# Compressed attention scores dealt out between the steps of a projection unit, and one projection unit moved ahead of the compressed values

**Profiler page.** The page is one execution under the profiler, slowest core; times in us unless marked ns, Lnnn a source line. Parts: engine busy times, 40 slices in busy tenths (PEclk is TensorE's granted clock), DMA queues, the critical chain, the costliest instruction groups (busy, mean ns, idle before and its releaser), DMA issues.

```text
span 1559.1 us, 17830 instructions
## 1 busy us (share of the span) xinstructions
PE 1470.6 (94%) x6954; PEld 778.8 (50%) x6955; DVE 565.8 (36%) x861; ACT 162.6 (10%) x312; POOL 67.0 (4%) x84
## 2 busy tenths in 40 slices
PE   5899999999989989999999999999999999999994
PEld 2678886788554454434434444434434434434331
DVE  4663657666652262212212222212212212222146
ACT  1001202123310040000000000000000000000000
POOL 6900000000000000000000000000000000000000
PEclk9999999999989989999999999999999999999997
DMA  9999778669757666999999999999999999999993
GB/s 395 420 401 396 285 308 353 243 272 361 295 210 289 271 245 250 387 405 422 421 422 422 421 423 421 422 422 422 421 422 422 422 422 422 422 422 422 422 422 134
DMA packets 81307, 576.10 MB, mean 370 GB/s; under 512 B 10227, under 2 KB 10611, under 8 KB 11379
## 3 DMA queue, kind: packets, MB, share of 16 engines
q1 hardware_dynamic: 78480, 568.36, 88.8%
q10 hardware_dynamic: 2788, 7.21, 1.2%
HBM read 573.18 MB, written 2.10 MB: 369 GB/s over the span
## 4 chain that ended last, share of the span: by engine, by line
PE 74%; DMA 16%; DVE 4%; issue 1%; ACT 1%; SPq 0%; POOL 0%; DVEq 0%; POOLq 0%
PE ps L1362 24%; DMA ring<-in_w_down 15%; PE ps L974 10%; PE ps L1336 8%; PE ps L1388 7%; PE ps L1261 7%; PE ps L1327 6%; PE ps L1000 4%; PE ps L1098 1%; PE ps L1120 1%; PE ps L993 1%; PE ps L1155 1%; DMA ring<-in_w_mod 1%; PE ps L1109 1%; PE ps L983 0%
## 5 line engine op out<-in xcount | busy, mean ns | idle before, releaser
L1362 PE MATMUL ps<-ring,keyval 128*64 128x512 f32 x1384 | 383.6, 594 | 0.0
L1362 PEld LDWEIGHTS ps<-ring,keyval 128*64 128x64 f32 x1384 | 120.1, 137 | 200.7 <-issue 197.0
L974 PE MATMUL ps<-featT,ring 128*128 128x256 f32 x928 | 215.1, 387 | 5.2 <-DVE featT L1485 3.5
L1931 DVE TENSOR_SCALAR keyval<-ps,cols 128x128 f32<-128x128 f32 x256 | 87.4, 403 | 298.8 <-PE ps L1336 298.8
L1388 PE MATMUL ps<-ring,work 128*64 128x512 f32 x640 | 173.6, 601 | 23.0 <-DMA ring<-in_w_down 23.0
L974 PEld LDWEIGHTS ps<-featT,ring 128*128 128x128 f32 x928 | 176.9, 194 | 31.2 <-issue 4.7
L1913 DVE TENSOR_TENSOR featT<-featT,ps 128x512 f32<-128x512 f32 x112 | 75.6, 685 | 208.8 <-PE ps L1327 208.8
L1336 PEld LDWEIGHTS ps<-work,queryT 128*128 128x128 f32 x1024 | 124.4, 194 | 36.9 <-issue 36.9
L1336 PE MATMUL ps<-work,queryT 128*128 128x128 f32 x1024 | 128.0, 279 | 1.5 <-DVE work L1922 1.5
L1327 PE MATMUL ps<-keyval,work 128*128 128x512 f32 x240 | 120.0, 612 | 0.0
L1362 PE MATMUL ps<-bias,keyval 128*64 128x512 f32 x264 | 116.9, 595 | 0.0
(11 more groups left out here) (295 smaller groups left out, 1241.9 us busy)
## 6 DMA issues: line engine op xcount, KB each, us to landing
ring<-in_w_gate SPq DMA_DIRECT2D x92, 1024.0 KB, 20.8
ring<-in_w_up SPq DMA_DIRECT2D x81, 1024.0 KB, 21.6
ring<-in_w_down SPq DMA_DIRECT2D x80, 1024.0 KB, 19.2
ring<-in_w_ada SPq DMA_DIRECT2D x64, 1024.0 KB, 7.0
ring<-in_w_in SPq DMA_DIRECT2D x40, 1024.0 KB, 9.3
ring<-in_w_mod SPq DMA_DIRECT2D x32, 1024.0 KB, 13.5
bias<-in_w_down SPq DMA_DIRECT2D x31, 1024.0 KB, 18.5
g1b<-in_w_up SPq DMA_DIRECT2D x30, 1024.0 KB, 22.9
```

Source lines behind the costliest of these rows:

```text
L974: return mm(ps[:, b, half * SEQ:(half + 1) * SEQ], lhsT, featT[:, k, :], start=first and half == 0, stop=final, skip_group_check=True)
L1362: last = mm(ps[e * WIN:(e + 1) * WIN, m, :], x_pair[:, k, e * WIN:(e + 1) * WIN], slots[pair_slot(j + e, first)][:, kk * BN:(kk + 1) * BN] ...
L1931: ins = dve.tensor_scalar(x_pair[:, k, :], ps[:, 6 + b % 2, (k % 4) * P:(k % 4 + 1) * P], cols[:, 3, k:k + 1], cols[:, 2, k:k + 1], ALU.mu ...
```

**Timings so far.**

| what | value |
|---|---|
| median of 3 executions | 1563.64 us (1559.45 to 1563.78) |
| the profiled execution, its own time | 1561.08 us |
| its span in the trace | 1559.1 us |
| TensorE busy | 1470.6 us, 94% of the span |
| VectorE / ScalarE busy | 565.8 us / 162.6 us |
| data moved | 576.10 MB, mean 370 GB/s |
| compressed scores on TensorE (L1068) | 272.1 to 276.1 us of the span, 32 products |
| transpose of their probabilities (L1077) | from 284.2 us |
| compressed values (L1083) | from 286.0 us |

**Reference program.**

```python
def hybrid_mixer(h, w_in, ...):
    proj = h @ w_in                                   # 256 x 2048 @ 2048 x 5144
    ...
    k_cmp = compress_blocks(heads(kb_c), ...)         # 15 compressed keys, 2 key heads
    v_cmp = compress_blocks(heads(vb_c), ...)
    ...
    sc = jnp.einsum('bqgrd,bngd->bgrqn', qi, kc) * SCALE      # compressed scores
    pc = masked_softmax(sc - slope * dist_c, dist_c >= 0)
    o_c = jnp.einsum('bgrqn,bngd->bqgrd', pc, vc)             # compressed values
    ...
    o_b = g[..., 0:1] * o_cmp + g[..., 1:2] * o_slc + g[..., 2:3] * o_win
```

**Patch.** The 16 compressed score products are cut into four parts of four. Each part stands ahead of one of the four contraction steps of the projection unit that followed the scores, instead of all ahead of the unit. The list keeps the item cmp_s, where VectorE and ScalarE do the softmax. The next projection unit, which stood between the values of blocks 2 and 3, now stands between the transposes of block 3 and the compressed values. With it go the two conditioning units woven in behind it. The order of the weight loads stays the same.

```diff
         (3, ...
             + do("scores", 3) + w(1) + do("cmp_s", 0) + w(1)
-            + do("cmp_t", 0) + do("turn", 3) + do("cmp_o", 0) + do("cmp_o", 1)
-            + do("values", 2) + w(1) + do("values", 3) + do("scores", 4) + w(1)),
+            + do("cmp_t", 0) + do("turn", 3) + w(1) + do("cmp_o", 0) + do("cmp_o", 1)
+            + do("values", 2) + do("values", 3) + do("scores", 4) + w(1)),
...
+BESIDE_CMP = next(u for u in SCHEDULE[SCHEDULE.index(("cmp_s", 0, 0)):] if u[0] == "win")
...
-            def project(gi, i):
+            def project(gi, i, with_scores=False):
...
                 for kk in range(kn):
+                    if with_scores:
+                        cmp_scores(kk)
                     k = i * kn + kk
...
-            def cmp_scores():
-                small_bank("cmp_s", 0, 0)
-                for blk in range(TB):
-                    for h in range(HB):
-                        last = mm(ps[:, SMALL, (blk * HB + h) * 16:(blk * HB + h) * 16 + NCMP],
-                                  queryT[:, h // 4, 4 + h % 4, blk * P:(blk + 1) * P], kcmpT[:, 0:NCMP],
-                                  start=True, stop=True)
-                last.then_inc(cmp_s, 1)
+            def cmp_scores(part):
+
+                if part == 0:
+                    small_bank("cmp_s", 0, 0)
+                blk, h0 = part // 2, part % 2 * 4
+                for h in range(h0, h0 + 4):
+                    last = mm(ps[:, SMALL, (blk * HB + h) * 16:(blk * HB + h) * 16 + NCMP],
+                              queryT[:, h // 4, 4 + h % 4, blk * P:(blk + 1) * P], kcmpT[:, 0:NCMP],
+                              start=True, stop=True)
+                if part == 3:
+                    last.then_inc(cmp_s, 1)
...
-                    project(a, b)
+                    project(a, b, (kind, a, b) == BESIDE_CMP)
...
-                elif kind == "cmp_s":
-                    cmp_scores()
```

**Outcome.** The edit hardly moved the run time (+0.48%).

The changed kernel takes 1569.60 us, the median of 5 executions (1568.23 to 1570.13), against 1562.89 us before, measured again beside it. The ratio is 1.0048, with a 95% interval of 1.0035 to 1.0061; it is not the quotient of the two medians, which is 1.0043. The kernel is slower by some 7 us, and the time lies above the predicted range.

What follows compares the result with a forecast made beforehand. TensorE, busy nearly without a gap, was taken to set the pace; -3.1 us saved, +3.7 us of waits and some half clock gave about +1 us at the end of scores 4, passed on: 1564.2 us, range 1559.5 to 1568.0.

Steps and rivals of the forecast that it cites:

- some half clock probably left in the thin stretch: Small products up to scores 4: some half clock remains, no size given; with the other terms about +1 us.
- waits of 3.7 us: Three new TensorE waits: scores' softmax 0.5 us, VectorE's taking of compressed values 1.4, bare copy for values 3 1.8.
- savings of 3.1 us: Two projection units, behind the compressed scores and the values of block 2, at full clock: about 1.5 and 1.6 us saved.
- the drop: Clock drop in the second projection unit: may only move to the values or the unit behind scores 4.
- a later wait of 1.76 us: TensorE's wait ahead of the row sums, where a clock drop in the unit behind scores 4 would vanish.
- foreseen 0.5: Transpose behind the compressed scores waits for their softmax, as scores end one contraction step before their unit: some 0.5 us.
- The late VectorE: VectorE's chain behind the scores starts 5 us later, two conditioning pairs precede the compressed values: about 1.4 us of waiting.
- The copy of the turned probabilities of block 3: ScalarE's 1.44 us copy between values 2 and values 3, no longer hidden under the projection unit: about 1.8 us with handovers.
- The side named as the strongest, faster: VectorE is free in time and the low clock disappears: 3 us saved, 1560.5 us; faster by over 0.3% had chance 0.08.
- slower by more than 0.3%: Whole kernel's time over 0.3% above the kernel before: chance 0.07.

**Why the prediction was wrong.**

**The main cause.** After the change TensorE's clock falls to half (granted clock 0.50) at about 296 us and stays there until 313 us. The thin attention work (small products) in that stretch takes 7.3 us longer for it: the values of block 2 took 5.4 us instead of 2.8, and the values of block 3 with the scores of block 4 ("scores 4") took 10.05 instead of 5.3. The whole kernel became 6.7 us slower by the medians. With five useless dense products put into the waits of the changed kernel, and nothing else changed, the clock stayed at full speed and the kernel took 1563.36 us, 0.13% above the kernel before.

**The step that failed** is the size of what the clock takes. The prediction said that "some half clock probably left in the thin stretch" comes, with waits of 3.7 us and savings of 3.1 us, to about +1 us, and that the drop might even vanish in a later wait of 1.76 us. That leaves some 0.4 us for the clock, for which it gave no working, and the time that it forecast, 0.6 us above the kernel before, has nothing for it. In the changed kernel half clock lasted 17 us, all ahead of that wait, and it lay on the path. The term should have been +7.3 us. In the same stretch of the kernel before it lasted some 3.4 us, twice, each time mostly inside a projection unit.

That the dense unit was moved away does not explain the 17 us by itself. With the unit moved and the scores left together, the same thin work followed without a dense unit, and half clock lasted 3.4 us. In the changed kernel the clock came back in scores 4, some 0.4 us before the next dense unit began at 313.73 us.

**Right: the two projection units.** They were to gain 1.5 and 1.6 us. The first unit with its scores and the transposes behind came out 1.0 us shorter, with a wait of 0.54 us in it (foreseen 0.5), and the second 1.6 us.

**Right: the waits.** The late VectorE was put at 1.4 us; the wait between the two compressed values grew from 0.79 to 1.98 us. The copy of the turned probabilities of block 3, which no work on TensorE hides any more, was put at 1.8 us; the wait for it is 1.58. With the clock held up by the added dense products, scores 4 ended 0.6 us later than before (307.02 instead of 306.43 us), so the sum without the clock was nearly right.

**Missed: that the two parts work together.** Each part was weighed by itself. With the unit moved alone the kernel took 1564.47 us (ratio 1.0026), and with the scores dealt out alone 1572.63 us (1.0077). Dealing the scores out starts VectorE's softmax 4.7 us later (280.74 instead of 276.08 us), behind it stand conditioning units of 2.4 us each, and TensorE runs out of work: for 4.43 us with the unit in its old place, where two of them come first, and for 1.98 us with the unit moved, where four do. The kernel before, with the second compressed values and their wait:

```profile
276.08 0.41 DVE L1594 SCALAR_TENSOR_TENSOR keyval<-ps,cmp_bias 128x240 f32<-128x240 f32 x1 [2.16 <-PE ps L1068]
...
287.79 1.13 PE L1083 MATMUL ps<-vblk,keyval 128*128 128x256 f32 x4 [0.79 <-DVE tokens L1621]
```

and the start of the softmax in the changed kernel:

```profile
280.74 0.41 DVE L1598 SCALAR_TENSOR_TENSOR keyval<-ps,cmp_bias 128x240 f32<-128x240 f32 x1 [7.01 <-PE ps L1073]
```

With the unit in its old place the clock fell during that wait and then slowed even the projection unit to 9.64 us. The move hides part of that wait, but it also takes the dense unit out of the thin stretch. Which of the two parts lengthens half clock from 3.4 to 17 us is not shown: with the scores dealt out alone it lasted 17 us as well, with the unit moved alone 3.4 us, which points to the late VectorE.

**The side named as the strongest, faster,** did not come: VectorE was not in time. What came, slower by more than 0.3%, had been given a chance of 0.07. The prediction counted waits in microseconds and did not ask what they do to the clock of the work behind them.

**What stays open.** When the clock falls is not settled. With a wait of 1.98 us ahead of the same thin work it fell at about 296 us in the changed kernel and at about 300 us in a kernel in which block 3's probabilities had a place of their own. Several kernels spread over 5 us or more from execution to execution, and the slower executions had the lower mean granted clock: with that place of its own, 0.974 at 1570.67 us against 0.979 at 1564.18 us. That fits a fall at another moment, but only one execution of each was profiled, and the kernel before spreads by 6 us too (1558.63 to 1564.71 us). Whether waits or thin products do it was not separated in the changed stretch either: when VectorE's conditioning work was put later, the wait came back at another place (2.89 us) and the kernel took 1567.36 us. Thin products can do it without a wait: in the kernel before the clock fell at about 275 us, when TensorE had been busy without a gap since before 260 us, and the last 3 us of that were the compressed scores, products of 15 columns. With these products dealt out, it stayed at full speed there. What ends half clock is open as well.

The Trainium skill, page "TensorE: Matmul & The Clock Gate", section "A second HAM failure mode: psum-queue depth-cycling", tells of a kernel in which frequent short rests between groups of matmuls make the clock swing between its levels, and of the throughput lost to that. The trace of the changed kernel agrees as far as it goes: the longest rest ahead of the fall was 1.98 us, and the work behind it took twice the time. The fall at about 275 us in the kernel before came without any rest.

**What to carry to other kernels.**

When a dense unit is moved out of a row of thin products with short waits, price the whole row at half clock as the bad case: here 5.3 us of thin work became 10. Do not count on the next dense work to bring the clock back: here it came back before it, or as late as 5 us into it. A producer dealt out between other work ends later; before doing so, follow its consumer's queue, as one start 4.7 us later on VectorE opened a wait of 4.43 us on TensorE. To tell whether a stretch suffers from its waits or from the clock, fill the waits with useless dense products: if the kernel gets faster, as here by 6.2 us by the medians, it is the clock.

**What the runs showed of the hardware that I had not expected.**

- Half clock can outlast the waits by far while TensorE counts as busy: from 298 to 310 us it was busy for 10.42 of 12 us, at 0.50 throughout. From 303.68 us it counted as busy without a gap, and the clock stayed at 0.50 past 313 us.
- The clock also fell without any rest in the kernel before, from 1.00 to 0.65 and 0.50 in the microseconds from 275 on, behind the compressed scores, in which TensorE was busy without a gap on products of 15 columns:

```profile
274.00:275.00 1.00, 1.00 (x11) 1.00 (x10) 0.00 (x0) 0.00 (x0) 0.00 (x0) 1.00 0.78 303
275.00:276.00 1.00, 1.00 (x8) 1.00 (x7) 0.00 (x0) 0.00 (x0) 0.00 (x0) 0.65 1.02 434
276.00:278.00 2.00, 2.00 (x4) 0.97 (x4) 1.38 (x4) 0.40 (x1) 0.00 (x0) 0.50 1.04 430
```

- Added work more than paid for itself: five products of 128x512, which kept TensorE busy for some 4.8 us in the stretch where it had waited, brought scores 4 forward by 6.7 us.
